# Column sums of six norms: more of the adding on GpSimd, fewer ones-matmuls, placed later

## What was changed

For six norms GpSimd adds further: sub-layer 0 block 4 down to two tiles (its squares were not added on GpSimd before), sub-layer 1 block 0 and sub-layer 2 blocks 1 to 4 down to one. `nst1` then does two matmuls or one, in place of eight or four, after the last addition. The two `nst` calls of each of these norms become one `nst1`, most of them at a later place in TensorE's list; for both blocks 4 the places of `nln` and `nrs` in ScalarE's list, and for sub-layer 2 block 4 also VectorE's `ntt`, move behind one `silu` and one `hd`.

```diff
+        def add_halves(sub, b):
+            for hf in range(2):
+                q.wait_ge(*padd(sub, b, hf))
+            lo, hi = H[:, b, 0:2, :], H[:, b, 4:6, :]
+            e.tensor_tensor(out=lo, in0=lo, in1=hi, op=ALU.add).then_inc(phalf.sem, phalf.up(sub, b))
+        def add_last(sub, b):
+            q.wait_ge(*phalf(sub, b))
+            e.tensor_tensor(out=hk(b, 0), in0=hk(b, 0), in1=hk(b, 1), op=ALU.add).then_inc(pone.sem, pone.up(sub, b))
+        def add_all(sub, b):
+            add_pairs(sub, b, 0)
+            add_pairs(sub, b, 1)
+            add_halves(sub, b)
+            if sub:
+                add_last(sub, b)
...
-        load(('wi', 0, 8), 3); load(('wi', 0, 4), 7); load(('wo', 0, 2), 0); load(('wo', 0, 3), 1, 1024)
+        add_all(0, 4); load(('wi', 0, 8), 3); load(('wi', 0, 4), 7); load(('wo', 0, 2), 0); load(('wo', 0, 3), 1, 1024)
...
+        def nst1(sub, b, bank):
+            take(bank, a_nln, sub, b)
+            bank_of["nst", sub, b] = bank
+            q.wait_ge(*(pone if sub else phalf)(sub, b))
+            n = 1 if sub else 2
+            for kt in range(n):
+                ins = e.matmul(pst(bank), lhsT=ONES, rhs=hk(b, kt), start=(kt == 0), stop=(kt == n - 1))
+            ins.then_inc(p_nst.sem, p_nst.up(sub, b))
...
-        unit(0, 0, 3, 2, 0, 7); unit(0, 0, 3, 2, 1, 6); nst(0, 4, 0, 3); nst(0, 4, 1, 3); unit(0, 0, 0, 3, 0, 2)
-        unit(0, 0, 0, 3, 1, 1); unit(0, 0, 1, 3, 0, 7); unit(0, 0, 1, 3, 1, 6); unit(0, 0, 2, 3, 0, 7)
+        unit(0, 0, 3, 2, 0, 7); unit(0, 0, 3, 2, 1, 6); unit(0, 0, 0, 3, 0, 2)
+        unit(0, 0, 0, 3, 1, 1); unit(0, 0, 1, 3, 0, 7); nst1(0, 4, 3); unit(0, 0, 1, 3, 1, 6); unit(0, 0, 2, 3, 0, 7)
...
-        unit(0, 5, 1, 1, 0, 6); nst(1, 0, 0, 7); unit(0, 5, 1, 1, 1, 5); nst(1, 0, 1, 7); unit(0, 5, 2, 1, 0, 6)
-        unit(0, 5, 2, 1, 1, 4); unit(0, 5, 3, 1, 0, 7); unit(0, 5, 3, 1, 1, 5); unit(0, 5, 0, 2, 0, 6)
+        unit(0, 5, 1, 1, 0, 6); unit(0, 5, 1, 1, 1, 5); unit(0, 5, 2, 1, 0, 6)
+        nst1(1, 0, 7); unit(0, 5, 2, 1, 1, 4); unit(0, 5, 3, 1, 0, 7); unit(0, 5, 3, 1, 1, 5); unit(0, 5, 0, 2, 0, 6)
...
-        m(1, 0, 1, 1, 5); g(1, 1, 0, 0, 4); nst(2, 1, 0, 6); g(1, 1, 0, 1, 7); nst(2, 1, 1, 6); m(1, 1, 0, 0, 5)
-        m(1, 1, 0, 1, 4); g(1, 1, 1, 0, 3); g(1, 1, 1, 1, 7); m(1, 1, 1, 0, 6); m(1, 1, 1, 1, 5); g(1, 2, 0, 0, 4)
+        m(1, 0, 1, 1, 5); g(1, 1, 0, 0, 4); g(1, 1, 0, 1, 7); m(1, 1, 0, 0, 5)
+        m(1, 1, 0, 1, 4); nst1(2, 1, 6); g(1, 1, 1, 0, 3); g(1, 1, 1, 1, 7); m(1, 1, 1, 0, 6); m(1, 1, 1, 1, 5); g(1, 2, 0, 0, 4)
...
-        nst(2, 2, 0, 7); nst(2, 2, 1, 7); o(1, 1, 0, 5); o(1, 2, 0, 6); o(1, 3, 0, 7); o(1, 4, 0, 5); o(1, 5, 0, 4)
-        o(1, 6, 0, 3); o(1, 7, 0, 6); o(1, 0, 1, 5); o(1, 1, 1, 4); nst(2, 3, 0, 7); o(1, 2, 1, 6); o(1, 3, 1, 5)
-        nst(2, 3, 1, 7); o(1, 4, 1, 6); o(1, 5, 1, 7); o(1, 6, 1, 5); o(1, 7, 1, 4); nst(2, 4, 0, 6)
-        unit(1, 0, 0, 1, 0, 3); unit(1, 0, 0, 1, 1, 2); unit(1, 0, 1, 1, 0, 5); unit(1, 0, 1, 1, 1, 1)
-        unit(1, 0, 2, 1, 0, 4); nst(2, 4, 1, 6); unit(1, 0, 2, 1, 1, 0); unit(1, 0, 3, 1, 0, 7); unit(1, 0, 3, 1, 1, 5)
+        nst1(2, 2, 7); o(1, 1, 0, 5); o(1, 2, 0, 6); o(1, 3, 0, 7); o(1, 4, 0, 5); o(1, 5, 0, 4)
+        o(1, 6, 0, 3); o(1, 7, 0, 6); o(1, 0, 1, 5); o(1, 1, 1, 4); o(1, 2, 1, 6); o(1, 3, 1, 5)
+        o(1, 4, 1, 6); o(1, 5, 1, 7); nst1(2, 3, 3); o(1, 6, 1, 5); o(1, 7, 1, 4); unit(1, 0, 0, 1, 0, 3); unit(1, 0, 0, 1, 1, 2); unit(1, 0, 1, 1, 0, 5); unit(1, 0, 1, 1, 1, 1)
+        unit(1, 0, 2, 1, 0, 4); unit(1, 0, 2, 1, 1, 0); unit(1, 0, 3, 1, 0, 7); nst1(2, 4, 6); unit(1, 0, 3, 1, 1, 5)
...
-        sq(0, 4, 0); sq(0, 4, 1); nap(0, 3, 4); nap(0, 3, 7); silu(0, 0, 3, 2); nln(0, 4); nrs(0, 4); silu(0, 0, 0, 3)
+        sq(0, 4, 0); sq(0, 4, 1); nap(0, 3, 4); nap(0, 3, 7); silu(0, 0, 3, 2); silu(0, 0, 0, 3); nln(0, 4); nrs(0, 4)
         nap(0, 4, 1); silu(0, 0, 1, 3); nap(0, 4, 4); silu(0, 0, 2, 3); nap(0, 4, 7); silu(0, 0, 3, 3); silu(0, 0, 0, 4)
...
-        nap(2, 3, 6); nap(2, 3, 7); sq(2, 4, 1); silu(1, 0, 0, 1); silu(1, 0, 1, 1); silu(1, 0, 2, 1); nln(2, 4)
-        nrs(2, 4); nap(2, 4, 0); nap(2, 4, 1); nap(2, 4, 3); nap(2, 4, 4); nap(2, 4, 6); nap(2, 4, 7); silu(1, 0, 3, 1)
+        nap(2, 3, 6); nap(2, 3, 7); sq(2, 4, 1); silu(1, 0, 0, 1); silu(1, 0, 1, 1); silu(1, 0, 2, 1); silu(1, 0, 3, 1)
+        nln(2, 4); nrs(2, 4); nap(2, 4, 0); nap(2, 4, 1); nap(2, 4, 3); nap(2, 4, 4); nap(2, 4, 6); nap(2, 4, 7)
...
-        hd(1, 0, 1, 1); hd(1, 0, 2, 1); ntt(2, 4, 0); ntt(2, 4, 1); nap(2, 4, 2); ntt(2, 4, 2); nap(2, 4, 5)
-        ntt(2, 4, 3); hd(1, 0, 3, 1); hd(1, 0, 0, 2); hd(1, 0, 1, 2); hd(1, 0, 2, 2); hd(1, 0, 3, 2); hd(1, 0, 0, 3)
+        hd(1, 0, 1, 1); hd(1, 0, 2, 1); hd(1, 0, 3, 1); ntt(2, 4, 0); ntt(2, 4, 1); nap(2, 4, 2); ntt(2, 4, 2); nap(2, 4, 5)
+        ntt(2, 4, 3); hd(1, 0, 0, 2); hd(1, 0, 1, 2); hd(1, 0, 2, 2); hd(1, 0, 3, 2); hd(1, 0, 0, 3)
```

More of the change, by code:

```diff
@@ L232, in build_nc @@
     d_wpg, d_idn = signal("d_wpg", 16), signal("d_idn", 16)
-    padd = signal("padd")
+    padd, phalf, pone = signal("padd"), signal("phalf"), signal("pone")
     (p_ada, p_ab, p_out, p_nst, p_v, p_kq, p_kqs, p_sc, p_pv, p_tr, p_uh, p_u, p_y, p_g, p_m, p_o) = (
@@ L450, in pool_program @@
         load(('wo', 0, 9), 4, 1024); load(('wv', 0), 0); load(('wi', 0, 18), 8); load(('wv', 1), 1)
-        load(('wi', 0, 19), 9); load(('wk', 0), 2); load(('wk', 1), 3); load(('wq', 0), 4); add_pairs(1, 0, 0)
-        add_pairs(1, 0, 1); add_pairs(1, 2, 0); add_pairs(1, 2, 1); add_pairs(1, 1, 0); add_pairs(1, 1, 1)
+        load(('wi', 0, 19), 9); load(('wk', 0), 2); load(('wk', 1), 3); load(('wq', 0), 4); add_all(1, 0)
+        add_pairs(1, 2, 0); add_pairs(1, 2, 1); add_pairs(1, 1, 0); add_pairs(1, 1, 1)
         add_pairs(1, 3, 0); add_pairs(1, 3, 1); add_pairs(1, 4, 0); load(('wq', 1), 5); add_pairs(1, 4, 1); load_wpg()
@@ L459, in pool_program @@
         load(('wg', 1, 0), 0); load(('wg', 1, 4), 4); load(('wi', 1, 2), 9); load(('wg', 1, 1), 1)
-        load(('wg', 1, 2), 2); load(('wg', 1, 5), 5); load(('wg', 1, 3), 3); add_pairs(2, 1, 0); add_pairs(2, 1, 1)
-        add_pairs(2, 2, 0); add_pairs(2, 2, 1); load(('wg', 1, 6), 0); load(('wg', 1, 7), 1); load(('wg', 1, 8), 2)
+        load(('wg', 1, 2), 2); load(('wg', 1, 5), 5); load(('wg', 1, 3), 3); add_all(2, 1)
+        add_all(2, 2); load(('wg', 1, 6), 0); load(('wg', 1, 7), 1); load(('wg', 1, 8), 2)
         load(('wg', 1, 9), 3); load(('wg', 1, 10), 4); load(('wg', 1, 11), 5); load(('wo_', 1, 0), 0)
@@ L464, in pool_program @@
         load(('wo', 1, 2), 4); load(('wi', 1, 0), 6); load(('wi', 1, 1), 7); load(('wo', 1, 3), 5, 1024)
-        load(('wo', 1, 0), 11); add_pairs(2, 3, 0); load(('wo', 1, 1), 0); add_pairs(2, 3, 1); load(('wi', 1, 4), 1)
-        add_pairs(2, 4, 0); load(('wi', 1, 5), 2); load(('wi', 1, 6), 3); add_pairs(2, 4, 1); load(('wi', 1, 7), 6)
+        load(('wo', 1, 0), 11); add_all(2, 3); load(('wo', 1, 1), 0); load(('wi', 1, 4), 1)
+        add_pairs(2, 4, 0); load(('wi', 1, 5), 2); load(('wi', 1, 6), 3); add_pairs(2, 4, 1)
+        add_halves(2, 4); add_last(2, 4); load(('wi', 1, 7), 6)
         load(('wi', 1, 8), 7); load(('wi', 1, 9), 9); load(('wi', 1, 10), 10); load(('wo', 1, 4), 11)
```

## What the kernel has to compute

```python
def rms_norm(x, g):
    y = x * rsqrt(mean(x * x, axis=-1, keepdims=True) + EPS)     # over 1024 features
    return y * g

h = rms_norm(x, g_ffn1) * (1 + sc1) + sh1                        # norm of sub-layer 0
a, b = split(h @ w_ffn1_in, 2);   x = x + 0.5 * gt1 * ((silu(a) * b) @ w_ffn1_out)
h = rms_norm(x, g_mix) * (1 + sc2) + sh2                         # norm of sub-layer 1
x = x + gt2 * token_mix(h, ...)                                  # attention + pooling, gated
h = rms_norm(x, g_ffn2) * (1 + sc3) + sh3                        # norm of sub-layer 2
a, b = split(h @ w_ffn2_in, 2);   x = x + 0.5 * gt3 * ((silu(a) * b) @ w_ffn2_out)
```

## The kernel as it stood

| what | value |
|---|---|
| time, median of 3 runs (lowest to highest) | 1537.65 us (1537.43 to 1537.74) |
| the profiled execution's own time | 1536.39 us |
| its span, on the slowest core | 1534.9 us |
| TensorE matmuls: busy, share of the span | 1475.9 us, 96% |
| VectorE / ScalarE / GpSimd busy | 855.8 / 469.0 / 106.7 us |
| ones-matmuls of the norms (L502) | 76, 379 ns in the middle, first start to end of one |
| additions on GpSimd (L432), 128 x 1024 bf16 | 18, 2260 ns mean |
| longest waits of TensorE by line | L502 on ScalarE 17.6 us, L514 on a DMA 10.4 us, L687 on a DMA 6.0 us |

### Its profile

One profiled execution on the slowest core, in us unless ns is written; L12 is line 12 of the kernel. 1 busy time (PEld: TensorE's weight loads), 2 busy tenths in 40 slices (PEclk: granted clock), 3 DMA queues, 4 the chain that ended last, 5 costly groups with the idle time before them and its releaser, 6 DMA issues.

```text
span 1534.9 us, 23102 instructions; the slowest of 8 cores (1523.8 to 1534.9 us)
## 1 busy us (share of the span) xinstructions
PE 1475.9 (96%) x7952; PEld 693.6 (45%) x7952; DVE 855.8 (56%) x1335; ACT 469.0 (31%) x657; POOL 106.7 (7%) x146
## 2 busy tenths in 40 slices
PE   2899999999999999998889999999999999999998
PEld 1344444444444444554544454444444444444443
DVE  3366475484564756878735568636353616162644
ACT  3460101101101047767655452624501010101010
POOL 1100000000000012200000000203000000000000
PEclk9999999999999999999999999999999999999999
DMA  9946545526525200610043354347033221211022
GB/s 204 240 94 103 110 111 111 139 47 144 137 49 110 42 18 1 174 34 2 2 109 71 58 124 76 61 83 129 16 56 56 42 42 19 44 28 28 1 111 110
DMA packets 28480, 120.23 MB, mean 78 GB/s; under 512 B 3280, under 2 KB 3536, under 8 KB 26320
## 3 DMA queue, kind: packets, MB, share of 16 engines
q0 software_dynamic: 17856, 63.09, 25.3%
q1 hardware_dynamic: 10512, 55.67, 11.0%
HBM read 169.24 MB, written 12.58 MB: 118 GB/s over the span
## 4 chain that ended last, share of the span: by engine, by line
PE 91%; DMA 3%; ACT 2%; issue 2%; DVE 1%; POOL 0%; DVEq 0%; ACTq 0%; POOLq 0%
PE ps L539 43%; PE ps L552 22%; PE ps L687 7%; PE ps L705 4%; PE ps L577 4%; PE ps L718 3%; DMA arena<-w_ada 2%; PE ps L564 2%; PE ps L663 2%; PE ps L601 1%; PE ps L628 1%; ACT arena L895 1%; DVE arena L1158 1%; PE ps L502 1%; ACT arena L897 1%
## 5 line engine op out<-in xcount | busy, mean ns | idle before, releaser
L539 PE MATMUL ps<-arena 128*128 128x512 bf16 x3136 | 681.7, 379 | 1.5 <-ACT arena L897 0.5
L895 ACT ACTIVATE arena<-ps 128x512 bf16<-128x512 f32 (+2 forms) x426 | 269.4, 653 | 931.2 <-PE ps L539 769.7
L539 PEld LDWEIGHTS ps<-arena 128*128 128x128 bf16 x3136 | 306.5, 98 | 372.7 <-issue 4.2
L1161 DVE SCALAR_TENSOR_TENSOR arena<-ps,arena 128x512 f32<-128x512 f32 (+1 forms) x500 | 360.5, 748 | 77.7 <-ACT arena L895 29.9
L1158 DVE TENSOR_TENSOR arena<-arena,ps 128x512 bf16<-128x512 bf16 x198 | 135.2, 688 | 420.4 <-PE ps L539 403.9
L552 PE MATMUL ps<-arena 128*128 128x512 bf16 x1584 | 345.0, 379 | 0.9 <-DVE arena L1158 0.9
L552 PEld LDWEIGHTS ps<-arena 128*128 128x128 bf16 x1584 | 154.9, 98 | 187.9 <-issue 1.6
L1158 DVE TENSOR_TENSOR arena<-arena 128x1024 bf16<-128x1024 bf16 (+11 forms) x229 | 175.5, 782 | 38.5 <-ACT arena L895 31.7
L687 PE MATMUL ps<-arena 128*128 128x512 bf16 x512 | 118.0, 383 | 6.0 <-DMA arena<-w_gate 6.0
L895 ACT ACTIVATE arena<-arena 128x512 f32<-128x512 f32 (+4 forms) x88 | 90.7, 1046 | 41.7 <-DVE arena L1161 24.3
L687 PEld LDWEIGHTS ps<-arena 128*128 128x128 bf16 x512 | 49.3, 98 | 65.4 <-issue 8.2
(11 more groups left out here) (54 smaller groups left out, 491.1 us busy)
## 6 DMA issues: line engine op xcount, KB each, us to landing
arena<-w_adat SPq DMA_DIRECT2D x48, 512.0 KB, 4.3
arena<-w_gate POOLq DMA_DIRECT2D x24, 512.0 KB, 6.7
arena<-w1i POOLq DMA_DIRECT2D x22, 512.0 KB, 8.2
arena<-w3i POOLq DMA_DIRECT2D x22, 512.0 KB, 5.1
arena<-x SPq DMA_DIRECT2D x5, 2048.0 KB, 15.0
outT<-arena SPq DMA_DIRECT2D x7, 1024.0 KB, 4.5
arena<-w_ada POOLq DMA_DIRECT2D x12, 512.0 KB, 32.9
arena<-w1o POOLq DMA_DIRECT2D x10, 512.0 KB, 8.0
```

What stands on the lines that cost most here:

```text
L539: ins = e.matmul(pst(bank), lhsT=wt[:, kt, :], rhs=hk(b, kt), start=(kt == 0), stop=(kt == 7))
L895: ins = e.activation(out=out, in_=in_, func=func, scale=scale)
L1161: e.scalar_tensor_tensor(out=out, in0=in0, scalar=scalar, in1=in1, op0=op0, op1=op1).then_inc(sig.sem, sig.up(*key))
```

## Expected

The prediction took TensorE to bound the kernel. Losses of 4.1 + 2.7 + 2.5 = 9.3 us, less what later waits absorb, on top of 1537.65 us before, gave a forecast of 1546 us, range 1539 to 1550.

## On the chip

Run time went up by 1.6%.

| | before | after |
|---|---|---|
| time, median | 1537.65 us | 1562.18 us |
| lowest to highest | 1536.82 to 1537.74 us | 1561.31 to 1562.60 us |
| the profiled execution | 1536.39 us | 1561.94 us |
| spans of the eight cores | 1523.8 to 1534.9 us | 1551.4 to 1560.4 us |

The change makes the kernel slower by 1.6%: ratio 1.016, 95% interval 1.0142 to 1.0178. In some executions one die runs at a lower clock and the time is far longer (1714.35 us was one); the ranges and ratios here, and the times of the experiments, leave those out.

The account below looks back on a forecast made before the run.

Parts of the forecast that it names:

- the loss of 4.1 us: Sub-layer 0 block 4: a 5.4 us wait for bank 7, with 1.3 us of matmuls saved, loses 4.1 us.
- only GpSimd's own time in sub-layer 1: Sub-layer 1 block 0: GpSimd needs 2.1 us more for the halves and some 1.1 us for the last addition.
- the forecast 5.4: Sub-layer 0 block 4: silu(1,3) ends near 106.8, TensorE wants bank 7 near 101.4, a wait of 5.4 us.
- forecast at 2.7 us lost: Sub-layer 1 block 0: the chain behind nst1 moves about 2.7 us; the unit at 561.78 already waited for it.
- forecast 1.8: Sub-layer 1 block 0: GpSimd adds until about 553.5 us, while TensorE reaches nst1 near 551.7.
- forecast at about nothing: Sub-layer 2: blocks 1 and 2 come to about nothing more.
- forecast at 2.5 us: Sub-layer 2: block 3's later logarithm, with a short wait on block 4's logarithm, loses about 2.5 us.
- The wait for `ox`: Sub-layer 2 block 3: ox, freeing the bank of the unit at 1076.0, follows the later logarithm; no slack.
- the amount by which the forecast moved the logarithm: Sub-layer 2 block 3: nst1 moves behind two more groups, the logarithm from 1064.2 to 1066.3 us.
- forecast as a short one: Sub-layer 2: a short wait on block 4's logarithm, counted within the about 2.5 us lost.
- The way to the other side: Whole kernel: waits lie mostly in overlooked slack, saved matmuls stay, about 1533.5 us; chance of faster 0.12.

## Afterwards

### Why the prediction of 1546 us was right in direction and too low by 16 us

The main cause is the norm of sub-layer 0 block 4, which costs 14.2 us of the some 26 by which the changed kernel's cores fall behind: with that norm alone put back, the kernel took 1547.05 to 1547.33 us, against 1562.18 us for the whole change and about 1537 us before. The step that failed is the loss of 4.1 us that the prediction gave this norm: a wait of 5.4 us for a PSUM bank, less 1.3 us for six matmuls saved. It had no term for what GpSimd's additions do to VectorE, nor for a lower clock behind a wait. In the lag of the weight loads behind the same loads of the kernel before, medians of eight cores, it measured:

- TensorE waits 6.2 us for block 3: a lag of 4.4 us behind the wait, and 1.7 us of ones-matmuls that no longer stand ahead of it. GpSimd's additions run beside VectorE's normalisation of block 3, and VectorE's operations with two inputs in SBUF went from 1.22 to 3.13 us, its scalings from 0.55 to 2.16 us. The prediction gave the additions no price in this norm, and only GpSimd's own time in sub-layer 1; it took VectorE to be untouched.
- The clock is lower after that wait, 1.8 us: matmuls start every 0.43 us instead of 0.216. The prediction let TensorE go on at full pace after a wait.
- TensorE waits 5.9 us for bank 7 (5.56 us of idle in the profile), close to the forecast 5.4: the sum, the logarithm, the exponential, the first `ntt` and `nap` and a second table load stand in ScalarE's order ahead of the `silu` that frees it.
- The clock is lower again, 1.7 us; six matmuls less give back 1.3 us.

The sum is 6.2 + 1.8 + 5.9 + 1.7 - 1.3 = 14.3 us, the lag of 14.2 but for rounding. That the additions hold VectorE up by themselves was shown with the kernel before and three such additions on other data: 1540.4 against 1536.47 us, with `ntt` at 3.13 us, and a lag of 6.0 us. The late places alone, with eight matmuls and nothing on GpSimd, took 1543.91 us, with a lag of 9.0 us. The two lags less the 1.3 us saved make 13.7 us, nearly the whole. With the additions held until VectorE was through, the changed kernel took 1555.46 us, and the wait on VectorE was gone. So the cost is neither GpSimd's alone nor the late places' alone.

The Trainium skill, "SBUF — State Buffer", section "Who interferes with whom", says that VectorE and GpSimd share a pair of SBUF ports under an exclusive lock, that a VectorE operation with two SBUF inputs contends there with a GpSimd operation that reads SBUF, as does one in a two-port mode, and that whoever issues first has the pair for a whole instruction. The trace agrees: an `ntt` of 3.13 us is 1.22 us and most of one addition, and GpSimd's additions rise from 2.12 to 2.91 us. VectorE's operations that read one input from PSUM kept their time beside GpSimd (two in 1.27 us at 982.96 us, after). The scaling has one SBUF input, and no run shows whether it ran in a two-port mode; that it slowed is shown.

The Trainium skill, "TensorE: Matmul & The Clock Gate", Part 1, has two clock states, with starts 426.7 and 215.7 ns apart at 512 columns. The trace agrees, with 0.43 and 0.216 us.

The other norms were read from the traces, and no run takes them one by one; with the norm of sub-layer 0 block 4 put back they cost some 10 us together:

- Sub-layer 1 block 0 was forecast at 2.7 us lost and measured 3.2: 1.92 us of waiting for GpSimd (forecast 1.8), and 1.52 us for ScalarE's chain, with shorter waits beside them and three matmuls saved. The mechanism was right.
- Sub-layer 2 block 1 was forecast at about nothing and lost 2.6 us, by a wait of 1.14 us for the last addition and one of 1.30 us for ScalarE. There block 2's additions stretched two `ntt` of block 1 from 2.36 to 5.12 us: again the price on VectorE that the forecast left out.
- Sub-layer 2 blocks 2 to 4 were forecast at 2.5 us and lost 5.4. The wait for `ox`, the VectorE operation that frees a bank, was forecast; it is 4.96 us, and after the matmuls saved ahead of it and waits that the kernel before had there, 2.1 us of it are lost, the amount by which the forecast moved the logarithm ahead of it. What was missing is the clock again, eight matmuls behind it 0.43 us apart (1.6 us), and the size of the wait on block 4's logarithm: 1.75 us, forecast as a short one.

The way to the other side, that the saved matmuls stay and the waits lie in slack (1533.5 us), did not occur: 4.6 us were saved, and some 29 us of waits and slow matmuls stood against them, since the kernel became 24.5 us slower.

### What to carry to other kernels

Before work is moved to GpSimd, see what VectorE does in that very window: beside additions of 2.1 us there, an `ntt` and a scaling of VectorE, from SBUF to SBUF, became 1.9 and 1.6 us longer in sub-layer 0, and the price falls on whoever waits for VectorE. A saved matmul is worth 0.22 us here, and a wait of TensorE of some 5 us cost its length and another 1 to 3 us at the lower clock, so a later place for a small matmul is checked first against every bank and tile that the engines behind it must free in their written order, and against what it covered in its old place.

### What the runs showed that I had not expected

- An `ntt` of VectorE took 3.13 us beside GpSimd's additions and 1.22 us without, a scaling 2.16 against 0.55 us; three additions took 7.83 us beside VectorE, and held until VectorE was through with block 3 two of them took 4.20 us. Both engines lose.
- After waits of 4 to 6 us, some 6 to 14 matmuls of 512 columns started 0.43 us apart before TensorE was back at 0.216 us. The cost of the same wait differed between cores: behind the wait for bank 7 core 3 lost 1.2 us in the changed kernel, core 0 2.8 us.
- In their old place the eight ones-matmuls also covered a wait: with them moved later and nothing on GpSimd, TensorE waited 0.83 us for ScalarE's last `nap` of block 3.
